# Four rotary rotations on the vector engine, moved ahead of a weight split that stood in front of each

## The chip, the cores and the metric

One core of one Trainium2 chip runs the kernel. The metric is the device time of one execution in microseconds (us), as the median over several executions; lower is better. The engines are called by the profile's names: PE (matrix products and transposes), DVE (vector), ACT (scalar), POOL and SP (which starts the weight transfers).

## The reference

Three layers follow one another on 256 rows of 1024 columns: differential attention with a squared-ReLU network, a chunked mLSTM with another such network, and a hybrid layer that joins retention and latent attention and has a third network. The change concerns the start of the third layer. There the normed rows are multiplied by one wide weight matrix, and the first 2 x 1024 of its columns are the retention's query and key, which are rotated:

```python
rq = rope(rq.reshape(B, S, RET_HEADS, RET_QK_DIM), pos)
rk = rope(rk.reshape(B, S, RET_HEADS, RET_QK_DIM), pos) * (RET_QK_DIM ** -0.5)
...
def rope(x, pos):
    x1, x2 = xf[..., :half], xf[..., half:]
    return concatenate([x1 * cos - x2 * sin, x2 * cos + x1 * sin])
```

Retention then needs the products of rotated queries and keys, for which both have to be transposed.

## The kernel before

**Groups and units.** Each product of activations with weights is a group of 512 output columns, and a group is cut into units of two chunks of 128 weight rows (512 KB; a last unit may have one chunk). SP loads the units in one fixed order into a ring of eight slots (`raw`), each as soon as PE has used the unit eight places before. ACT makes the high part of a unit (`w_hi`, line 1304), DVE the low part by a subtraction (`w_lo`, line 1769), and PE forms three products for each pair of high and low parts (lines 730 to 732), 12 matrix instructions for a unit of two chunks.

**Orders written out by hand.** Every engine has its own program over the same groups. On ACT and DVE, `dense(name, slots)` goes through the units of a group; at unit u it first splits all weights up to unit u + `AHEAD` (6), and then does whatever stands in the slot of that number. I call the unit six places ahead the far one. Nothing on an engine passes anything else in its order.

**The retention's query and key.** Four groups, `rq0`, `rq1`, `rk0` and `rk1`, of four units each, give them. They are followed by `uq0`, `uq1`, `uq2` (a unit of two chunks and one of one chunk each) and by `ukv0` to `ukv3` (one unit each). Behind the last unit of each of the four, ACT copies its two banks with the row norm into `work[:, 0]` (line 1349, two instructions; "the emptying" below). In slot 0 of the group behind it DVE rotates (`ret_rotate`, lines 1877 to 1884): six instructions from `work[:, 0]` into `work[:, 1]`, with `l_work` as scratch. PE transposes the rotated rows, four 128x128 pieces behind unit 2 of that group and four behind unit 3 (`ret_turn`, line 761; for `rk1` these stand behind the last units of `uq1` and `uq2`), and it waits for the rotation there. DVE copies each turned bank to its place (`ret_copy`, line 1795).

The lines of the order that matter here:

```python
def run_group(name, each, slots=None, part=slice(None)):      # every engine
    for n, unit in list(enumerate(groups[name]["units"]))[part]:
        each(unit)
        if slots and n in slots:
            slots[n]()
...
def dense(name, slots=None, part=slice(None), ahead=AHEAD):    # DVE
    run_group(name, lambda u: split_until(u[0] + ahead), slots, part)
...
dense("rq1", {2: lambda: ret_turn("rq0", 0), 3: lambda: ret_turn("rq0", 1)})   # PE
```

`AHEAD_0` is `AHEAD - 1`, so 5. POOL starts two transfers of constants for the retention (`c_decay`, 768 KB, and `c_mask`, 192 KB) shortly before these groups.

Of the kernel before, what the change touches and what calls it, by code (L numbers as in the profile page):

```python
# [30 lines left out]
AHEAD_0 = AHEAD - 1  # L31
# [248 lines left out]
def build(nc, w, out):  # L280
# [5 lines left out]
    with ExitStack() as ctx:  # L286
# [317 lines left out]
        def turn_bank(name):  # L604
            return turn_ps[:, turn[name]["index"] % 2, :]

        def wait_turn(eng, name):

            eng.wait_ge(turn_filled, turn[name]["index"] + 1)
# [28 lines left out]
        def run_group(name, each, slots=None, part=slice(None)):  # L638
# [5 lines that stand above are left out]
# [16 lines left out]
        def _(sp):  # L660
# [38 lines left out]
            for item in stream:  # L699
                if item[0] == "unit":  # L700
                    _, k, src, chunks, ncols = item
                    load(k, src, chunks, ncols)
                    if k < 3:
                        load_x(k + 1)
                    if k == RING - 1:
                        load_small()
                else:
                    _, k, w1, w2, _ = item
                    load_up(w1, k, 0)
                    with sp.Fori(1, FF // HALF) as i:  # L710
                        load_up(w1, k - 4, None, i)
                        load_down(w2, k, None, i)
                    load_down(w2, k + 60, FF // HALF - 1)
# [569 lines left out]
        def _(act):  # L1283
# [28 lines left out]
            def split_turn(name):  # L1312

                wait_turn(act, name)
                for src, hi, _, scale in split_parts(name):
                    if scale is None:
                        act.activation(hi, src, ACT.Copy).then_inc(turn_act, 1)
                    else:
                        act.activation(hi, src, ACT.Copy, scale=scale).then_inc(turn_act, 1)
# [440 lines left out]
        def _(dve):  # L1760
# [11 lines left out]
            def split_until(k):  # L1772
                while split_to[0] <= min(k, total_units - 1):
                    split_unit(split_to[0])
                    split_to[0] += 1

            def dense(name, slots=None, part=slice(None), ahead=AHEAD):
                run_group(name, lambda u: split_until(u[0] + ahead), slots, part)
# [11 lines left out]
            def copy_turn(name, dst, src):  # L1790
                if turn[name]["act_end"] > turn[name]["act"]:
                    dve.wait_ge(turn_act, turn[name]["act_end"])
                else:
                    wait_turn(dve, name)
                dve.tensor_copy(dst, src).then_inc(turn_dve, 1)
# [79 lines left out]
            def rotate(o1, o2, t1, t2, x1, x2, cos, sin):  # L1875

                mark(dve.tensor_tensor(o1, x1, cos, ALU.mult))
                n = mark(dve.tensor_tensor(t1, x2, sin, ALU.mult))
                mark(dve.tensor_tensor(o2, x2, cos, ALU.mult))
                mark(dve.tensor_tensor(t2, x1, sin, ALU.mult))  # L1880
                own(n)
                mark(dve.tensor_tensor(o1, o1, t1, ALU.subtract))
                own()
                return dve.tensor_tensor(o2, o2, t2, ALU.add)

            def spread_to(ap, axis, shape):
                return ap.unsqueeze(axis).to_broadcast([P, *shape])
# [329 lines left out]
            def ret_rotate(name):  # L2217

                n = ("rq0", "rq1", "rk0", "rk1").index(name)
                dve.wait_ge(group_act, groups[name]["act_end"])  # L2220
                if n:
                    wait_turn(dve, ("rq0", "rq1", "rk0")[n - 1] + "b")
                    dve.wait_ge(ret_roped, n)
                src, dst = (work[:, i, :, :].rearrange("p t (h d) -> p t h d", h=2) for i in range(2))
                tmp = [l_work[:, i * HALF:(i + 1) * HALF].rearrange("p (t h d) -> p t h d", t=TT, h=2)
                       for i in range(2)]
                cos, sin = (spread_to(trig[:, i, :, 0:P], 2, [TT, 2, P]) for i in (1, 0))
                rotate(dst[:, :, :, 0:P], dst[:, :, :, P:], tmp[0], tmp[1], src[:, :, :, 0:P], src[:, :, :, P:],
                       cos, sin).then_inc(ret_roped, 1)

            def ret_copy(name, half):
                n = ("rq0", "rq1", "rk0", "rk1").index(name)
                turn_name = f"{name}{'ab'[half]}"
                c = 4 * (n % 2) + 2 * half
                copy_turn(turn_name, (rq_t if n < 2 else rk_t)[:, c:c + 2, :],
                          turn_bank(turn_name).rearrange("p (c s) -> p c s", c=2))
# [116 lines left out]
            dense("rq0", {0: shared_key, 1: lambda: split_turn("lat.0"), 2: lambda: split_turn("lat.2"),  # L2353
                          3: lambda: split_turn("lat.4")})
            for name, before in (("rq1", "rq0"), ("rk0", "rq1"), ("rk1", "rk0")):
                dense(name, {0: lambda before=before: ret_rotate(before), 2: lambda before=before: ret_copy(before, 0),
                             3: lambda before=before: ret_copy(before, 1)})
            dense("uq0", {0: lambda: ret_rotate("rk1")})
            dense("uq1", {1: lambda: ret_copy("rk1", 0)})
            dense("uq2", {1: lambda: ret_copy("rk1", 1)})  # L2360
            for n in range(4):
# [245 lines left out]
```

## Time and profile before

| | |
|---|---|
| median of 3 runs | 1164.61 us (1163.46 to 1165.85) |
| the profiled execution: its own time | 1162.83 us |
| its span, first to last instruction | 1161.0 us |
| PE busy | 1151.7 us, 99% of the span |
| DVE busy | 750.6 us, 65% |
| ACT busy | 623.6 us, 54% |
| POOL busy | 67.9 us, 6% |
| TensorE clock granted | 1.00 of full speed throughout |

PE is filled almost without a gap, so time can only come out of what is left between its instructions, or out of the number of them. The profiled execution took 1.83 us more than its span.

### The profile page before, as it was taken

What the parts mean: (1) busy time and instruction counts of PE and PEld (TensorE: products, weight loads), DVE (VectorE), ACT (ScalarE), POOL (GpSimd) and SP (SyncE); (2) the same over time, 40 slices, a digit from 0 to 9 for tenths busy, and PEclk for the clock granted to TensorE, in tenths of its full rate; (3) what the DMA queues carried; (4) which work ended last, traced back from release to release, by engine and by line L of the source; (5) the groups of instructions that cost most, each with busy time, mean ns of one, the idle gap of its engine ahead of it and who ended that gap; (6) DMA issues with size and microseconds to landing.
All of it is one profiled execution on the core that took longest, in us unless ns stands there. A gap on an engine that the chain in (4) does not pass through costs nothing.

```text
span 1161.0 us, 15868 instructions
## 1 busy us (share of the span) xinstructions
PE 1151.7 (99%) x5704; PEld 958.0 (83%) x5710; DVE 750.6 (65%) x1009; ACT 623.6 (54%) x959; POOL 67.9 (6%) x80
## 2 busy tenths in 40 slices
PE   9999999999999999999999999999999999999998
PEld 6787888888888888888897887788888888888887
DVE  5977656646685766655668779555745666566564
ACT  6687544445568555435456455566654455354444
POOL 3001100000000100000040043000000000000000
PEclk9999999999999999999999999999999999999999
DMA  9543555556555455555566555444565546555542
GB/s 302 191 138 118 172 190 191 189 185 194 164 165 152 160 190 187 191 188 190 174 185 212 164 164 164 135 119 127 174 196 184 185 140 217 182 197 182 196 154 103
DMA packets 95442, 203.44 MB, mean 175 GB/s; under 512 B 7901, under 2 KB 11637, under 8 KB 95392
## 3 DMA queue, kind: packets, MB, share of 16 engines
q1 hardware_dynamic: 94048, 199.68, 53.9%
q0 software_dynamic: 1184, 3.04, 0.9%
q8 instruction: 30, 0.49, 0.2%
q14 instruction: 20, 0.16, 0.0%
q10 hardware_dynamic: 160, 0.07, 0.0%
HBM read 201.70 MB, written 1.06 MB: 175 GB/s over the span
## 4 chain that ended last, share of the span: by engine, by line
PE 97%; DMA 1%; DVE 1%; ACT 0%; SPq 0%; issue 0%; POOL 0%; ACTq 0%
PE pair L730 18%; PE pair L732 18%; PE pair L731 18%; PE pair L846 8%; PE turn_ps L846 8%; PE turn_ps L848 4%; PE pair L848 4%; PE score L730 4%; PE score L732 4%; PE score L731 4%; PE turn_ps L761 4%; DMA x<-in_x 1%; DMA raw<-in_w_in 1%; PE score L1174 0%; PE score L1175 0%; PE score L975 0%
## 5 line engine op out<-in xcount | busy, mean ns | idle before, releaser
L1769 DVE TENSOR_TENSOR w_lo<-raw,w_hi 128x1024 fp32r<-128x1024 f32 (+2 forms) x380 | 455.3, 1224 | 171.9 <-ACT w_hi L1304 170.9
L1304 ACT ACTIVATE w_hi<-raw 128x1024 fp32r<-128x1024 f32 (+2 forms) x380 | 388.8, 1048 | 214.1 <-DMA raw<-in_mlp_w 63.2
L730 PE MATMUL pair<-w_hi,a_both 128*128 128x512 f32 (+3 forms) x528 | 211.5, 401 | 0.0
L732 PE MATMUL pair<-w_hi,a_both 128*128 128x512 f32 (+3 forms) x528 | 203.6, 386 | 0.0
L731 PE MATMUL pair<-w_lo,a_both 128*128 128x512 f32 (+3 forms) x528 | 202.9, 384 | 0.0
L846 PE MATMUL pair<-a_both,w_hi 128*128 128x512 f32 x384 | 142.4, 397 | 0.0
L846 PE MATMUL turn_ps<-a_both,w_hi 128*128 128x512 f32 x384 | 141.0, 395 | 0.0
L732 PEld LDWEIGHTS pair<-w_hi,a_both 128*128 128x128 f32 x528 | 99.1, 188 | 20.1
L730 PEld LDWEIGHTS pair<-w_hi,a_both 128*128 128x128 f32 x528 | 99.3, 188 | 18.8 <-issue 0.7
L731 PEld LDWEIGHTS pair<-w_lo,a_both 128*128 128x128 f32 x528 | 99.5, 188 | 18.2 <-issue 1.0
L848 PE MATMUL turn_ps<-a_both,w_lo 128*128 128x256 f32 x384 | 107.5, 280 | 0.0
L848 PE MATMUL pair<-a_both,w_lo 128*128 128x256 f32 x384 | 107.5, 280 | 0.0
L1815 DVE TENSOR_TENSOR up_sum<-pair,up_low 128x512 f32<-128x512 f32 x24 | 16.6, 691 | 120.7 <-ACT up_low L1368 120.7
L846 PEld LDWEIGHTS pair<-a_both,w_hi 128*128 128x128 f32 x384 | 72.0, 188 | 17.7 <-DVE a_both L1787 0.9
L1368 ACT ACTIVATE up_low<-pair 128x512 f32<-128x512 f32 x24 | 14.3, 595 | 134.6 <-PE turn_ps L848 134.6
L846 PEld LDWEIGHTS turn_ps<-a_both,w_hi 128*128 128x128 f32 x384 | 72.0, 187 | 16.9
L848 PEld LDWEIGHTS pair<-a_both,w_lo 128*128 128x128 f32 x384 | 72.5, 189 | 1.0
L848 PEld LDWEIGHTS turn_ps<-a_both,w_lo 128*128 128x128 f32 x384 | 72.5, 189 | 0.0
L730 PE MATMUL pair<-w_hi,h_hi 128*128 128x512 f32 x168 | 66.1, 393 | 0.0
L730 PE MATMUL score<-w_hi,h_hi 128*128 128x512 f32 x168 | 66.0, 393 | 0.0
L731 PE MATMUL pair<-w_lo,h_hi 128*128 128x512 f32 x168 | 65.7, 391 | 0.0
L731 PE MATMUL score<-w_lo,h_hi 128*128 128x512 f32 x168 | 65.7, 391 | 0.0
(403 smaller groups left out, 1676.7 us busy)
## 6 DMA issues: line engine op xcount, KB each, us to landing
raw<-in_mlp_w SPq DMA_DIRECT2D x128, 512.0 KB, 3.3
raw<-in_w_in SPq DMA_DIRECT2D x64, 512.0 KB, 3.7
raw<-in_w_up SPq DMA_DIRECT2D x32, 512.0 KB, 3.5
raw<-in_w_down SPq DMA_DIRECT2D x32, 512.0 KB, 3.2
raw<-in_attn_w_in SPq DMA_DIRECT2D x24, 512.0 KB, 5.6
raw<-in_mlstm_w_in SPq DMA_DIRECT2D x24, 512.0 KB, 3.8
raw<-in_w_br SPq DMA_DIRECT2D x16, 512.0 KB, 4.6
raw<-in_attn_w_out SPq DMA_DIRECT2D x8, 512.0 KB, 3.7
```

Source lines behind the costliest of these rows:

```text
L730: pe.matmul(o, hi, whi, start=start, stop=False)
L731: pe.matmul(o, hi, wlo, start=False, stop=False)
L732: return pe.matmul(o, lo, whi, start=False, stop=stop)
L761: last = pe.transpose(bank[:, j * P:(j + 1) * P], src, by)
L846: pe.matmul(ups[i][:, b, :], w_hi[:, slot, cols], a_both[:, c, :, :], start=c == 0, stop=False)
L848: last = pe.matmul(ups[i][:, b, S:], w_lo[:, slot, cols], a_hi[:, c, :], start=False, stop=c == DC - 1)
L1304: act.activation(w_hi[:, k % RING, 0:n], raw[:, k % RING, 0:n], ACT.Copy).then_inc(hi_ready, 1)
L1368: act.activation(up_low[:, 2 * i:2 * i + 2, :], ups[i][:, :, S:], ACT.Copy).then_inc(up_copied, 1)
L1769: dve.tensor_tensor(w_lo[:, k % RING, 0:n], raw[:, k % RING, 0:n], w_hi[:, k % RING, 0:n], ALU.subtract).then_inc(lo_ready, 1)
L1815: dve.tensor_tensor(up_sum[:, 2 * i:2 * i + 2, :], ups[i][:, :, 0:S], up_low[:, 2 * i:2 * i + 2, :], ALU.add)\
```

## The change

In each of the four slots 0 in which DVE rotates, the split of the far unit (the one six places ahead) stood in front of the rotation. Now unit 0 of the group splits only up to five places ahead, which is what the group before has done already; the rotation comes first, and the far unit's split follows with the splits of unit 1. For `rq1`, `rk0` and `rk1` the order on DVE changes from "far split, rotate, split, split, copy, split, copy" to "rotate, far split, split, split, copy, split, copy". For `uq0` it changes from "far split, rotate, split" to "rotate, far split, split". No instruction is added or left out, and the programs of the other engines are as they were.

```diff
             for name, before in (("rq1", "rq0"), ("rk0", "rq1"), ("rk1", "rk0")):
-                dense(name, {0: lambda before=before: ret_rotate(before), 2: lambda before=before: ret_copy(before, 0),
-                             3: lambda before=before: ret_copy(before, 1)})
-            dense("uq0", {0: lambda: ret_rotate("rk1")})
+                dense(name, {0: lambda before=before: ret_rotate(before)}, slice(0, 1), AHEAD_0)
+                dense(name, {2: lambda before=before: ret_copy(before, 0), 3: lambda before=before: ret_copy(before, 1)},
+                      slice(1, 4))
+            dense("uq0", {0: lambda: ret_rotate("rk1")}, slice(0, 1), AHEAD_0)
+            dense("uq0", None, slice(1, None))
             dense("uq1", {1: lambda: ret_copy("rk1", 0)})
             dense("uq2", {1: lambda: ret_copy("rk1", 1)})
```

## Rows read from the trace of the kernel before

**Rows 1.** The page: engine, busy us, share of the span, instructions.
```profile
PE 1151.7 (99%) x5704; PEld 958.0 (83%) x5710; DVE 750.6 (65%) x1009; ACT 623.6 (54%) x959; POOL 67.9 (6%) x80
```

**Rows 2.** Waits of PE's weight loads from 629.6 us on: total us, times, longest.
```profile
PEld turn_ps L761 <- DVE work L1884: 1.5, 1, 1.5
PEld turn_ps L761 <- DVE x L1872: 0.5, 1, 0.5
PEld score L1137 <- DVE ret L1795: 0.4, 1, 0.4
```

**Rows 3.** Chain that ended last, 616.9 to 629.6 us: start, us, what.
```profile
616.94 6.43 DMA raw<-in_w_in
...
623.46 1.07 ACT w_hi L1304
...
624.55 1.23 DVE w_lo L1769
625.78 0.60 DVE work L1877
...
628.82 0.70 DVE work L1884
629.53 0.04 issue
629.57 0.66 PE turn_ps L761 x4
```

**Rows 4.** Timeline of PE: start, us, instruction, idle before it and releaser.
```profile
628.14 0.39 PE L732 MATMUL pair<-w_hi,a_both 128*128 128x512 f32 x1
629.57 0.66 PE L761 MATMUL turn_ps<-square,work 128*128 128x128 f32 x4 [1.04 <-DVE work L1884]
629.98 0.47 PE L730 MATMUL pair<-w_hi,a_both 128*128 128x512 f32 x1
...
638.75 0.39 PE L730 MATMUL pair<-w_hi,a_both 128*128 128x512 f32 x1
...
641.24 0.39 PE L732 MATMUL pair<-w_hi,a_both 128*128 128x512 f32 x1
641.47 0.60 PE L761 MATMUL turn_ps<-square,work 128*128 128x128 f32 x4
641.82 0.48 PE L730 MATMUL pair<-w_hi,a_both 128*128 128x512 f32 x1
...
670.32 0.48 PE L730 MATMUL pair<-w_hi,lat_hi 128*128 128x512 f32 x1
```

**Rows 5.** Timeline of DVE: start, us, instruction, idle before it and releaser.
```profile
620.89 0.48 DVE L1787 SCALAR_TENSOR_TENSOR lat_lo<-turn_ps,gains,lat_hi 128x256 fp32r<-128x256 f32 x1 [0.16 <-ACT lat_hi L1319]
624.55 1.23 DVE L1769 TENSOR_TENSOR w_lo<-raw,w_hi 128x1024 fp32r<-128x1024 f32 x1 [3.18 <-ACT w_hi L1304]
...
635.35 1.23 DVE L1769 TENSOR_TENSOR w_lo<-raw,w_hi 128x1024 fp32r<-128x1024 f32 x1 [1.18 <-ACT w_hi L1304]
...
639.62 0.69 DVE L1884 TENSOR_TENSOR work<-work,l_work 128x512 f32<-128x512 f32 x1
```

**Rows 6.** Timeline of ACT: the emptyings of `rq0`, `rq1`, `rk0`, `rk1`.
```profile
620.75 1.26 ACT L1349 ACTIVATE work<-pair,rstd 128x512 f32<-128x512 f32 x2
...
633.10 1.27 ACT L1349 ACTIVATE work<-pair,rstd 128x512 f32<-128x512 f32 x2 [1.83 <-PE pair L732]
...
644.94 1.26 ACT L1349 ACTIVATE work<-pair,rstd 128x512 f32<-128x512 f32 x2 [2.61 <-PE pair L732]
...
656.77 1.27 ACT L1349 ACTIVATE work<-pair,rstd 128x512 f32<-128x512 f32 x2 [2.63 <-PE pair L732]
```

**Rows 7.** Stretches: us, busy us of PE, PEld, DVE, ACT, POOL, clock, DMA share, GB/s.
```profile
628.37:629.57 1.20, 0.16 (x1) 0.00 (x1) 1.17 (x3) 1.06 (x1) 0.00 (x0) 1.00 0.55 203
629.57:640.00 10.43, 10.43 (x50) 8.71 (x51) 9.22 (x12) 4.45 (x6) 0.00 (x0) 1.00 0.53 153
```

**Rows 8.** Tile `raw`, weight transfers of the whole kernel, then of 616 to 632 us.
```profile
DMA to landing us min/median/max: 2.6/3.6/11.4
DMA to landing us min/median/max: 4.3/5.2/6.4
```

**Rows 9.** Timeline of POOL: its transfers of `c_decay` and `c_mask`.
```profile
615.92 0.62 POOL L2553 DMA_DIRECT2D ret_s<-in_c_decay  x1
616.54 0.56 POOL L2554 DMA_DIRECT2D mask<-in_c_mask  x1
```

## The prediction

> **What bounds the kernel now.** I read the page first: PE is busy for 99% of the span and every other engine for 65% or less [rows 1]. DVE's work as such therefore costs nothing; it counts only where PE stands still for it. So the second view is the table of waits, for PE's weight loads, which are the first instructions held when PE has to wait. From 629.6 us on it lists one wait for the rotated rows, `work L1884`, of 1.5 us, and behind it two waits of 0.5 and 0.4 us for other things [rows 2]. There are eight places at which PE needs rotated rows (two turns for each of four rotations) and only one of them waits. That is the whole stake of this change, unless it makes something worse.
>
> The third view is the chain that ended last, around that wait. It runs from a weight transfer started at 616.94 that took 6.43 us, over ACT's split, over DVE's split of the same unit (624.55), over the six instructions of the rotation (625.78 to 629.52) to PE's transposes at 629.57 [rows 3]. The unit is number 2 of `rk0`, six places ahead of unit 0 of `rq1`. The rotation has no use for it; it merely stands behind it. What the rotation does need is the emptying of `rq0`, and that was over at 620.75 + 1.26 = 622.01 [rows 6]. DVE had finished its last earlier piece at 621.37 and then sat idle for 3.18 us until the far unit's high part was there [rows 5].
>
> **The size of the wait.** Two of the turns, lined up on PE's timeline [rows 4]. At the one that waits, 1.84 us pass from the start of the last product before it (628.14) to the start of the first product behind it (629.98). At the corresponding turn of the second rotation it is 641.82 - 641.24 = 0.58 us. The difference is 1.26 us. The idle note in the row says 1.04 and the wait table 1.5; the first counts from the modelled end of the product, the second from the last weight load, so neither is the time lost. 1.26 is what PE's own pace lost, and I take that.
>
> **The change, part by part.** *First rotation.* In the new order DVE reaches it at 621.37 and waits for the emptying until 622.01; with the 0.05 us or so of a handover it starts at 622.06. It takes 629.53 - 625.78 = 3.75 us [rows 3], so it is done at 625.81. PE arrives at its turn one product pace behind 628.14; that pace is 641.47 - 641.24 = 0.23 [rows 4], so at 628.37. The rotation is 2.56 us early, and the 1.26 us are gone.
>
> *First far split.* It ran from 624.55; now it runs behind the rotation, from 625.81 to about 627.04. Its reader is PE at unit 2 of `rk0`, which begins at 638.75 [rows 4], 637.49 with the saving. It has 10.4 us to spare. Cost: nothing.
>
> *The other three rotations.* The second started behind its far split (635.35 + 1.23 = 636.58) and ended at 639.62 + 0.69 = 640.31 [rows 5], while PE got there at 641.47: 1.16 us to spare already. It will now start at the end of its emptying, 633.10 + 1.27 = 634.37 [rows 6], some 2.1 us sooner by the old clock. Nothing is saved by that, since nobody waits. The third and fourth are alike: their emptyings end at 646.20 and 658.04 and none of their turns appears among PE's waits [rows 2, 6]. The fourth is the one whose far unit has the nearest reader, as the units of `uq0` to `uq2` are shorter: the far unit is `ukv0`. Its split would end near 658.04 + 0.05 + 3.75 + 1.23 = 663.07, and PE reads it at 670.32 [rows 4], 669.06 with the saving. It has 6.0 us. Cost: nothing; if that cover were gone, every us of lateness would be one of PE's.
>
> *What else stands behind the moved pieces.* The order on DVE from the next split on is the old one, and the pair of rotation and split takes as long as before, so the following splits and copies start no later. ACT waits for a rotation only ahead of the next emptying (633.10 [rows 6], against 625.81), PE's banks for turns are freed by the copies, whose place is unchanged, and SP waits for PE's use of a unit, never for a DVE split. No wait is added to any queue.
>
> *One rule that speaks against it.* DVE takes its instructions strictly in the order of the program: the row shows it idle for 3.18 us in front of a split, with the finished emptying behind that split unused [rows 5, 6]. The Trainium skill has this as a rule (TensorE: Matmul & The Clock Gate, "Architectural detail: the array is 16x 32x32, not 1x 128x128", on queue depths): ScalarE and VectorE are strict first in, first out, and only TensorE can pull weight loads ahead. The trace agrees. Read against the change, the same rule says that the rotation's wait for the emptying now holds all later splits, where it used to come after one of them; by the margins above this stays a zero in the sum, and it is the second rival below.
>
> **Sum.** 1.26 us off the profiled execution: span 1161.0 to 1159.7, its own time 1162.83 to 1161.57. Does it reach the end? Behind the wait PE runs without a gap (10.43 of 10.43 us busy [rows 7]), and the only waits of other kinds left in the rest of the kernel that are worth naming are 0.5 and 0.4 us long [rows 2]. Both are for work that itself follows PE (a sum into x, a copy of a turned bank), so they move along and do not eat the saving. The granted clock is 1.00 in the waiting stretch and behind it [rows 7], so no clock comes back on top. The median of the runs shown, 1164.61, lies 1.78 above the profiled execution; the same step from it gives 1163.35 us, a change of 0.11%. A measurement of this kernel can tell about 0.2% (2.3 us) from no change, so I expect "no change" as the verdict, with the saving visible in the traces.
>
> **How large the wait is in other executions.** It hangs on one transfer. From its landing (616.94 + 6.43 = 623.37) to the turn 6.20 us pass [rows 3], so PE waits only if the landing is later than 628.37 - 6.20 = 622.17, which is a transfer of over 5.23 us. In this stretch the transfers take 4.3 to 6.4 us with a median of 5.2; over the kernel it is 2.6 to 11.4, median 3.6 [rows 8]. The stretch is crowded because POOL starts 960 KB of constants in it, at 615.92 and 616.54 [rows 9], just ahead of this load. That is part of the program, so the wait should be there in most executions, between 0 and some 1.3 us. With the longest transfer anywhere (11.4) it would be 1.2 + 5.0 = 6.2 us, all of which the new order would save as well; I hold that for rare. So the bounds of the gain are 0 and 6.2, and I take 1.26, the row of the place itself.
>
> **The rivals.**
>
> *Nothing to gain, or given back (0.14).* Either the transfer usually lands before 622.2, as the median of 5.2 us would have it, or the later small wait at the first retention score (0.4 us, for the copy of the last turned bank [rows 2]) grows by what PE gains. The copy stands behind splits that wait for their transfers; should these run at their own pace and not PE's, PE would arrive 1.26 us sooner and wait 1.66 there. Against it: SP starts each transfer when PE has used a unit, so they move too. Time 1164.6.
>
> *Slower (0.06).* The emptying comes late, the rotation sits at the head of DVE's queue, and the splits behind it are starved. It decides at 10.4 us of lateness for the first far unit and 6.0 us for `ukv0`; above that PE waits for the rest. An emptying as late as the longest transfer exceeds the present one (11.4 - 6.4 = 5.0 us) would still fit in both. If it were 10 us late, PE would lose 4.0 us at `ukv0`, giving 1168.6. I see nothing in the rows that would cause that: the emptyings follow PE's last product directly in three of four cases [rows 6].
>
> *More than the forecast (0.10).* The unprofiled executions have a longer transfer here: 7.6 us would make a wait of 2.4 us, and the time 1162.2 or less.
>
> *The forecast (0.70).* 0.5 to 2 us off, 1163.3.
>
> **Range and chances.** The forecast's own band is 1162.6 to 1164.1. The runs shown scatter by 1.2 us to either side of their median, so a new median may be off by about that much; with the rivals at zero and at 2.4 us I put the range at 1161.3 to 1165.8. Faster by over 0.2%: 0.14, of the case of a longer wait and a little of the forecast with favourable scatter. Slower by over 0.2%: 0.06. Within 0.2%: 0.80.
>
> **What the profile of the changed kernel would show.** On DVE, the rotation of `rq0` directly behind the last `lat_lo`, starting at the end of ACT's emptying near 622.0, and the far split behind it near 625.8. In PE's waits, no line for `work L1884` and no idle note at the turn near 628.4; the distance from product to product across it 0.58 us in place of 1.84. In the chain, no transfer from 616.94. Far splits of the other three groups behind their rotations, with PE never waiting for `w_lo`. A span near 1159.7. I would be wrong if PE waited at this turn still (then the rotation is held by the emptying and not by the split), if it waited longer at the first score, or if a wait for `w_lo` came up.

## The result and the profile after

The changed kernel takes 1161.53 us (median of 9 runs, 1160.62 to 1162.16); the kernel before took 1163.46 us in the same comparison (9 runs, 1162.25 to 1165.85). The ratio is 0.9979 with a 95% interval of 0.9969 to 0.9989, so it is faster by 0.21%, between 0.11% and 0.31%. The forecast was 1163.3 us and a gain of 1.26 us; the measured gain is 1.9 us, with an interval from 1.3 to 3.6 us that hardly excludes the forecast by itself. In a later comparison with more runs of the kernel before it is 3.1 us (ratio 0.9975, 0.9964 to 0.9986), which does. The time lies in the stated range, but the chance of 0.80 for "no change" was misplaced. The profiled execution had a span of 1158.8 us and took 1160.62 us.

The place of the change looks as forecast. PE's timeline, then DVE's, then ACT's, around the first turn of `rq0` (start, us, instruction, idle before it):

```profile
627.42 0.40 PE L732 MATMUL pair<-w_hi,a_both 128*128 128x512 f32 x1
627.66 0.60 PE L761 MATMUL turn_ps<-square,work 128*128 128x128 f32 x4
628.01 0.48 PE L730 MATMUL pair<-w_hi,a_both 128*128 128x512 f32 x1
```
```profile
620.16 0.48 DVE L1787 SCALAR_TENSOR_TENSOR lat_lo<-turn_ps,gains,lat_hi 128x256 fp32r<-128x256 f32 x1 [0.17 <-ACT lat_hi L1319]
621.32 0.69 DVE L1877 TENSOR_TENSOR work<-work,trig 128x512 f32<-128x512 f32 x1 [0.67 <-ACT work L1349]
...
624.46 0.69 DVE L1884 TENSOR_TENSOR work<-work,l_work 128x512 f32<-128x512 f32 x1
625.06 2.35 DVE L1769 TENSOR_TENSOR w_lo<-raw,w_hi 128x1024 fp32r<-128x1024 f32 x2
```
```profile
620.03 1.26 ACT L1349 ACTIVATE work<-pair,rstd 128x512 f32<-128x512 f32 x2
623.52 1.06 ACT L1304 ACTIVATE w_hi<-raw 128x1024 fp32r<-128x1024 f32 x1 [2.23 <-DMA raw<-in_w_in]
```

From product to product across the turn it is 628.01 - 627.42 = 0.59 us, against 1.84 in [rows 4]. DVE waits for the emptying (0.67 us) and no longer for a split (3.18 us in [rows 5]); the rotation is done at 625.15, 2.5 us before PE comes. The last row of ACT is the one to remember: the far unit's high part now starts at 623.52 after a transfer of 7.2 us, longer than the 6.43 of [rows 3], and PE never waits for it. The transfer of the far unit (tile `raw`, started at 616.2):

```profile
DMA to landing us min/median/max: 7.2/7.2/7.2
```

The waits of PE's weight loads from 605 us to the end (total, times, longest) have no line for `work L1884` and none for the first retention score, which was 0.4 us in [rows 2]:

```profile
PEld turn_ps L761 <- DVE x L1872: 0.5, 1, 0.5
PEld pair L846 <- DVE a_both L1787: 0.3, 1, 0.3
```

No wait for `w_lo` came up. The span is 2.2 us shorter, and not all of that is the change's. Lining up PE's weight loads of the two traces one by one gives three steps: 0.7 us within the first 12 us of the kernel, 1.25 us at the turn, and 0.2 us at the first retention score. The first step lies in the loading of x, before anything that the change touches, and differs from one execution to the next. For the profiled pair the term of 1.26 us thus came out as 1.25. That the runs show more needed other traces.

### The profile page after: what moved, and what is told of

Same layout as the page of the kernel before. It is cut to its first block, busy times and chain, and to the rows that moved or that the text cites. A ratio compares the mean times of both kernels' runs of the same rounds, so it can differ in the third digit from the quotient of the medians.

```text
span 1158.8 us, 15874 instructions
## 1 busy us (share of the span) xinstructions
PE 1151.4 (99%) x5710; PEld 958.2 (83%) x5710; DVE 751.1 (65%) x1009; ACT 623.5 (54%) x959; POOL 68.0 (6%) x80
## 4 chain that ended last, share of the span: by engine, by line
PE 99%; DMA 0%; ACT 0%; DVE 0%; POOL 0%; issue 0%; SPq 0%; ACTq 0%
PE pair L730 18%; PE pair L732 18%; PE pair L731 18%; PE pair L846 8%; PE turn_ps L846 8%; PE turn_ps L848 4%; PE pair L848 4%; PE score L730 4%; PE score L731 4%; PE score L732 4%; PE turn_ps L761 4%; PE score L1174 0%; PE score L1175 0%; DMA x<-in_x 0%; PE score L975 0%; PE pair L806 0%
```

## The experiments

Each was timed in turn with runs of the kernel before on the same chip, in three batches on three chips: 24 of these runs in the first batch (`e1`, `e2`, `e3`, `after_again`; median 1164.88 us, 1161.98 to 1167.43), 26 in the second (`e5` to `e8`; 1164.34, 1162.04 to 1166.60), 14 in the third (`e4`; 1165.14, 1163.32 to 1167.02). The changed kernel itself was timed in the first batch and in the comparison above. Where a run of the second or third batch is set against it, the difference crosses chips, and the medians of the kernel before lie up to 1.7 us apart (1163.46 to 1165.14). I therefore give a second count beside it, of two differences to the kernel before that are each taken within one batch: the changed kernel is 1.9 or 3.1 us faster than it.

### Which of the four rotations

`e1_first_only` moves only the rotation of `rq0`:

```diff
-            for name, before in (("rq1", "rq0"), ("rk0", "rq1"), ("rk1", "rk0")):
+            dense("rq1", {0: lambda: ret_rotate("rq0")}, slice(0, 1), AHEAD_0)
+            dense("rq1", {2: lambda: ret_copy("rq0", 0), 3: lambda: ret_copy("rq0", 1)}, slice(1, 4))
+            for name, before in (("rk0", "rq1"), ("rk1", "rk0")):
...
```

> Only the rotation of rq0 goes ahead of its far split; the other three stand as before. Theory A (one wait, at the first turn of rq0, is all there is to gain): time as of the changed kernel, 1.3 to 2.0 us under the kernel before, no wait of PE for work L1884, the product distance across the turn 0.58 us. Theory B (the other three rotations, or the copy ahead of the first retention score, bring a part of it): 0.3 to 0.7 us slower than the changed kernel, with the wait of 0.4 us at the first score still there.

`e2_other_three` moves only the others:

```diff
+            dense("rq1", {0: lambda: ret_rotate("rq0"), 2: lambda: ret_copy("rq0", 0), 3: lambda: ret_copy("rq0", 1)})
+            for name, before in (("rk0", "rq1"), ("rk1", "rk0")):
+                dense(name, {0: lambda before=before: ret_rotate(before)}, slice(0, 1), AHEAD_0)
...
+            dense("uq0", {0: lambda: ret_rotate("rk1")}, slice(0, 1), AHEAD_0)
```

> The rotations of rq1, rk0 and rk1 go ahead of their far splits; that of rq0 stays behind it. Theory A: time as of the kernel before, within 0.5 us, with the wait of about 1 us for work L1884 at the first turn. Theory B: 0.3 to 0.7 us faster than the kernel before.

`after_again` is the changed kernel:

> The changed kernel once more, on the chip of these experiments. If the gain is the 1.26 us that the trace of before shows: 1.0 to 1.6 us under before. If unprofiled executions wait longer than the profiled one did: 1.8 us or more, and the executions of before scatter more widely than those of this kernel.

Measured: `e1_first_only` 1161.57 us (ratio 0.9970, 0.9958 to 0.9981), `e2_other_three` 1164.84 us (0.9997, 0.9988 to 1.0007), `after_again` 1161.82 us (0.9975, 0.9964 to 0.9986). Theory A holds: the first rotation brings everything that can be measured, the other three nothing. (One sign of theory B was there too: the trace of `e1_first_only` still has 0.4 us of wait at the first score. It costs too little to show in the time.) The gain on this chip is 1164.88 - 1161.82 = 3.1 us, and the scatter has gone with it: 7 executions of the changed kernel lie between 1161.30 and 1162.11, 24 of the kernel before between 1161.98 and 1167.43. What was removed is something that varies by several us.

The profile of `e2_other_three`, which still has the old order at the first rotation, happened to catch a bad one. Its chain (start, us, what):

```profile
617.36 8.11 DMA raw<-in_w_in
...
625.54 1.07 ACT w_hi L1304
...
626.64 1.22 DVE w_lo L1769
627.87 0.60 DVE work L1877
...
631.66 0.86 PE turn_ps L761 x4
```

The same chain as in [rows 3], with a transfer of 8.11 us in place of 6.43. And PE's timeline behind it:

```profile
628.56 0.39 PE L732 MATMUL pair<-w_hi,a_both 128*128 128x512 f32 x1
631.66 0.86 PE L761 MATMUL turn_ps<-square,work 128*128 128x128 f32 x4 [2.71 <-DVE work L1884]
632.17 0.78 PE L730 MATMUL pair<-w_hi,a_both 128*128 128x512 f32 x1
632.74 0.63 PE L731 MATMUL pair<-w_lo,a_both 128*128 128x512 f32 x1
633.17 0.63 PE L732 MATMUL pair<-w_hi,a_both 128*128 128x512 f32 x1
...
636.84 0.47 PE L730 MATMUL pair<-w_hi,a_both 128*128 128x512 f32 x1
```

From product to product 632.17 - 628.56 = 3.61, which is 3.61 - 0.58 = 3.03 us more than without a wait. Behind it the products stand 0.43 us apart where they stood 0.23 apart before, until 635.3. The stretches of the same trace (us, busy PE, PEld, DVE, ACT, POOL, granted clock, DMA share, GB/s) say why:

```profile
620.00:628.76 8.76, 8.76 (x41) 7.04 (x39) 3.75 (x6) 4.15 (x6) 0.00 (x0) 1.00 0.79 262
632.00:635.20 3.20, 3.20 (x10) 2.63 (x9) 3.20 (x4) 0.00 (x0) 0.00 (x0) 0.50 0.01 3
636.00:660.00 24.00, 24.00 (x115) 19.86 (x114) 17.82 (x24) 9.51 (x12) 0.00 (x0) 1.00 0.48 140
```

TensorE was granted half its clock, 1.2 in place of 2.4 GHz, for some 3.3 us behind the wait. PE's busy share is 100% in the slow stretch; only the clock column and the pace show it. The price is read from the first transpose of the turn to the first product behind the next turn. In the kernel before that is 629.57 [rows 4] to this row of the same trace, 3.63 us:

```profile
633.20 0.47 PE L730 MATMUL pair<-w_hi,a_both 128*128 128x512 f32 x1
```

Here it is 631.66 to 636.84, so 5.18 us: the half clock costs 1.55 us on top of the wait. As 0.10 us of that lies in the transposes and so in the 3.03 above, the wait alone is 2.93 us. The Trainium skill (TensorE: Matmul & The Clock Gate, "Part 1: The HAM clock gate") has it that the full clock is granted for activity and that an idle TensorE falls back to the lower of two levels. The trace agrees: 1.00 up to the wait, 0.50 behind it, and 1.00 again from 636.0 on.

### The kernel before, three more times

> The kernel before, profiled once more. If the profiled execution of before was one with a short transfer: the far unit's transfer from about 617 us takes over 7 us, PE waits 2 us or more for work L1884, and in some of these executions products stand 0.43 us apart behind the turn. If it was typical: 6 to 6.5 us and a wait of 1.0 to 1.4 us.

> The same once more: how long the transfer and the wait are, and whether the clock falls behind it.

> The same once more: how long the transfer and the wait are, and whether the clock falls behind it.

The stretch 631 to 636 us of the first, second and third of them (columns as above; the clock is a mean over the stretch):

```profile
631.00:636.00 5.00, 4.20 (x14) 3.51 (x15) 4.71 (x6) 0.21 (x1) 0.00 (x0) 0.66 0.13 51
```
```profile
631.00:636.00 5.00, 5.00 (x25) 4.15 (x24) 3.82 (x5) 2.61 (x4) 0.00 (x0) 1.00 0.44 139
```
```profile
631.00:636.00 5.00, 5.00 (x18) 4.01 (x19) 3.94 (x4) 0.40 (x1) 0.00 (x0) 0.66 0.12 47
```

Put together with the two traces that have the old order at this place, shortest transfer first. "Total" is what PE takes from the last product before the turn to the first product behind the next turn, over the 3.80 us that it takes without a wait (0.58 to cross the turn, then 3.22). "Clock" is what the part of it from the first transpose on takes over 3.63 us, and "wait" is the rest.

| execution | transfer | wait | clock | total | its time |
|---|---|---|---|---|---|
| `before_look2` | 5.49 | 0.31 | 0 | 0.31 | 1162.86 |
| before, the one shown | 6.43 | 1.26 | 0 | 1.26 | 1162.83 |
| `before_look3` | 7.74 | 2.57 | 1.55 | 4.12 | 1166.41 |
| `e2_other_three` | 8.11 | 2.93 | 1.55 | 4.48 | 1166.93 |
| `before_look1` | 8.63 | 3.45 | 1.55 | 5.00 | 1167.23 |

The threshold worked out in the prediction, a transfer of 5.23 us, fits to 0.06 us: in all five rows the wait is the transfer less 5.17 or 5.18. The part from the first transpose on takes 3.63 us in the first two rows and 5.18 us in the other three, and nothing in between. The mean of the five totals is 3.0 us, near the 3.1 us by which the medians differ. The timed runs show the fall of the clock too: in the first batch, ten runs of the kernel before have a mean granted clock of 0.998 or 0.999 and took 1165.49 to 1167.43 us, and the other fourteen have 1.000 and took 1161.98 to 1164.93 us. (In the other two batches these figures part the runs less cleanly.)

What was untypical is the transfer of the one trace that the prediction had. The seven other traces with the constants early, those of the experiments further down included, had 7.2 and 7.5 us (the changed kernel twice), 7.8 (`e1_first_only`), 7.1 (`e5`), 8.5 (`e6`), 5.8 (`e7`) and 7.0 (`e8`). Of twelve, the one I read was the third shortest.

`before_look2` has one more thing: 0.6 us of wait at another rotation, that of `rk1`, behind the far split of `ukv0`:

```profile
652.59 5.92 DMA raw<-in_w_ukv
...
659.70 0.06 DVE w_lo L1769
...
664.72 0.66 PE turn_ps L761 x4
```

So the fourth rotation is held up too in some executions, by 0.3 to 0.4 us of PE's pace; with `e2_other_three` at a ratio of 0.9997 that is below what can be measured.

### Why the transfer is long

`e3_constants_later` keeps the old order and lets POOL start its two transfers some 17 us later:

```diff
+            pool.wait_ge(group_act, groups["rq1"]["act_end"])
             pool.dma_start(ret_s[:, :, :], w["c_decay"]).then_inc(decay_loaded, 16)
             pool.dma_start(mask[:, :], w["c_mask"]).then_inc(decay_loaded, 16)
```

> The order of the kernel before, but POOL starts its 960 KB of constants only when rq1 is emptied, some 17 us later. If the crowded transfer makes the wait: the far unit's transfer from about 617 us takes under 5.2 us (4 to 5), the wait for work L1884 is gone or under 0.3 us, and the time is that of the changed kernel, 1.3 to 2 us under before. If the transfer is long without the constants too: 6 us, a wait of 1 us or more, no change of time.

Measured: 1161.73 us (0.9974, 0.9965 to 0.9984), 1161.16 to 1162.55, which is the changed kernel's time and scatter without its change. The far unit's transfer, the one started at 616.9, and POOL's timeline:

```profile
DMA to landing us min/median/max: 3.9/3.9/3.9
```
```profile
633.35 0.62 POOL L2554 DMA_DIRECT2D ret_s<-in_c_decay  x1 [17.34 <-ACT work L1349]
633.98 0.56 POOL L2555 DMA_DIRECT2D mask<-in_c_mask  x1
```

3.9 us against 5.5 to 8.6 in twelve traces: the 960 KB that POOL starts at 615.9 and 616.5 [rows 9] make this one transfer long and its length uncertain. PE has no wait for `work L1884` in this trace.

`e4_after_constants_later` does both:

> The changed kernel with POOL's constants 17 us later as well. If order and crowding are two ends of one wait: within 0.3 us of the changed kernel and of the kernel before with the constants later. If the crowded transfers cost something beside this wait: 0.5 us or more faster than either.

Measured: 1162.10 us (0.9973, 0.9964 to 0.9983), 1161.38 to 1162.55. Nothing on top; its far unit took 3.4 us:

```profile
DMA to landing us min/median/max: 3.4/3.4/3.4
```

Order and crowding are two ends of one wait, and either one removes it.

### The wait and the clock by themselves

Here the transfers are out of play: the changed kernel, with n more products like the rotation's second one in front of the first rotation, each with a wait for itself.

```diff
+                if n == 0:
+                    for _ in range(5):          # 8 in the other one
+                        mark(dve.tensor_tensor(tmp[0], src[:, :, :, P:], sin, ALU.mult))
+                        own()
                 rotate(dst[:, :, :, 0:P], dst[:, :, :, P:], tmp[0], tmp[1], src[:, :, :, 0:P], src[:, :, :, P:],
```

> The changed kernel with five more DVE products of the rotation's kind in front of the first rotation (each with a wait for itself, so some 0.72 us), which fill the scratch with what the rotation writes there anyway. They use up the 2.6 us that the rotation has to spare and make PE wait 5 x 0.72 - 2.6 = 1.0 us, whatever the transfers do. Theories A and C alike: 1.0 us slower than the changed kernel, granted clock 1.00 behind the wait, little scatter.

> The same with eight: PE waits 8 x 0.72 - 2.6 = 3.2 us. Theory A: 3.2 us slower than the changed kernel. Theory C: the clock falls to half behind the wait for some 3 us in most executions, 1.3 us more: 4.5 us slower than the changed kernel, and the profile shows products 0.43 us apart behind the turn.

`e7_five_extra` took 1162.97 us (0.9987, 0.9978 to 0.9996), 1.2 to 1.4 over the changed kernel's two medians (0.6 to 1.7 by the second count, as it is 1.4 us faster than the kernel before). The wait in its profile is 630.58 - 628.75 - 0.58 = 1.25 us, and the clock stays at 1.00:

```profile
628.75 0.39 PE L732 MATMUL pair<-w_hi,a_both 128*128 128x512 f32 x1
...
630.58 0.48 PE L730 MATMUL pair<-w_hi,a_both 128*128 128x512 f32 x1
```
```profile
630.17:640.00 9.83, 9.83 (x48) 8.22 (x49) 9.79 (x13) 4.34 (x5) 0.00 (x0) 1.00 0.54 160
```

`e8_eight_extra` took 1167.07 us (1.0025, 1.0016 to 1.0034), 5.3 to 5.5 over the changed kernel (4.7 to 5.8 by the second count). Its profile has a wait of 632.93 - 628.92 - 0.58 = 3.43 us and behind it 4.77 us in place of 3.22 up to the next turn, 1.55 us for the clock, 4.98 in all:

```profile
628.92 0.39 PE L732 MATMUL pair<-w_hi,a_both 128*128 128x512 f32 x1
632.52 0.66 PE L761 MATMUL turn_ps<-square,work 128*128 128x128 f32 x4 [3.21 <-DVE work L1884]
632.93 0.68 PE L730 MATMUL pair<-w_hi,a_both 128*128 128x512 f32 x1
...
637.70 0.47 PE L730 MATMUL pair<-w_hi,a_both 128*128 128x512 f32 x1
```
```profile
633.40:636.40 3.00, 3.00 (x9) 2.32 (x8) 3.00 (x5) 0.00 (x0) 0.00 (x0) 0.50 0.00 1
```

Theory A, by which only the wait counts, gives 3.2 (3.43 with the wait of the trace) and falls by either count. Theory C stands: the 4.98 us of the trace are a little under the first count and within the second.

`e5_two_splits_first` goes the other way from the change, with `AHEAD + 1` where it has `AHEAD_0`:

```diff
-                dense(name, {0: lambda before=before: ret_rotate(before)}, slice(0, 1), AHEAD_0)
+                dense(name, {0: lambda before=before: ret_rotate(before)}, slice(0, 1), AHEAD + 1)
...
-            dense("uq0", {0: lambda: ret_rotate("rk1")}, slice(0, 1), AHEAD_0)
+            dense("uq0", {0: lambda: ret_rotate("rk1")}, slice(0, 1), AHEAD + 1)
```

> The opposite of the change: two far splits (units six and seven ahead) stand in front of each rotation. From the rows of before: the first rotation starts behind a split that can start at 626.8 at the earliest, ends near 631.8, and PE waits some 3.4 us at its first turn; the rotation of rq1 and that of rk1 end some 1.3 and 1.2 us behind PE's arrival, that of rk0 0.5 us ahead of it. Theory A (the wait alone costs): 5 to 7 us slower than the changed kernel. Theory C (a wait of some 3 us also lowers TensorE's granted clock behind it): 1 to 2 us more than the sum of the waits.

Measured: 1169.41 us (1.0048, 1.0032 to 1.0064), 7.6 to 7.9 over the changed kernel (7.0 to 8.1 by the second count). The three turns named in advance wait, and no other:

```profile
PEld turn_ps L761 <- DVE work L1884: 6.7, 3, 3.3
```
```profile
627.92 0.39 PE L732 MATMUL pair<-w_hi,a_both 128*128 128x512 f32 x1
631.23 0.66 PE L761 MATMUL turn_ps<-square,work 128*128 128x128 f32 x4 [2.92 <-DVE work L1884]
631.64 0.48 PE L730 MATMUL pair<-w_hi,a_both 128*128 128x512 f32 x1
...
636.41 0.48 PE L730 MATMUL pair<-w_hi,a_both 128*128 128x512 f32 x1
...
644.46 0.39 PE L732 MATMUL pair<-w_hi,a_both 128*128 128x512 f32 x1
646.13 0.66 PE L761 MATMUL turn_ps<-square,work 128*128 128x128 f32 x4 [1.28 <-DVE work L1884]
646.54 0.48 PE L730 MATMUL pair<-w_hi,a_both 128*128 128x512 f32 x1
```

By PE's pace the waits are 3.72 - 0.58 = 3.14 us, 2.08 - 0.58 = 1.50 us and, for `rk1`, 1.41 us; the clock adds 4.77 - 3.22 = 1.55 us behind the first of them. Behind the other two it stays up:

```profile
646.13:675.00 28.87, 27.68 (x130) 22.61 (x131) 21.03 (x28) 13.50 (x18) 0.00 (x0) 1.00 0.54 163
```

The sum is 7.6 us, which meets the 7.6 to 7.9 measured.

### A step further

The copy of the last turned bank stands behind a far split as the rotations did. `e6_copy_first` is the changed kernel with that put first too:

```diff
-            dense("uq2", {1: lambda: ret_copy("rk1", 1)})
+            dense("uq2", None, slice(0, 1))
+            dense("uq2", {1: lambda: ret_copy("rk1", 1)}, slice(1, 2), AHEAD_0)
```

> The changed kernel, and in uq2 the copy of the last turned bank goes ahead of the far split in the same way. The profiles show a wait of 0 to 0.4 us at the first retention score for this copy: 0 to 0.4 us faster than the changed kernel, no line for that wait, nothing slower.

Measured: 1161.22 us (0.9977, 0.9967 to 0.9988), 0.3 to 0.6 us under the changed kernel's medians, but from another comparison, with an interval that covers the changed kernel's 0.9975 and 0.9979. The wait at the first score is absent from its trace, as it was from that of the changed kernel shown above, while `after_again` has 0.2 us of it. Within their batches the two gain the same, 3.12 us here and 3.06 us for `after_again`. Whether this is a gain stays open.

## Why the prediction was right in its place and wrong in its size

**What bounds the kernel; the one stake.** Right. The first turn of `rq0` is the place, shown by `e1_first_only` and `e2_other_three` from both sides.

**Rotation at 622.06, done at 625.81, 2.56 us early.** Right: 2.5 us early in the trace after. Five extra products of 0.72 us, less this margin, should make PE wait 1.1 us, and it waited 1.25; eight should give 3.3 us, and it was 3.43.

**The far splits cost nothing; no wait for `w_lo`.** Right in every trace of the new order. The slower rival did not come.

**The other three save nothing.** Right for what can be measured; one execution of the kernel before had a wait of 0.6 us in the list at the fourth, 0.3 to 0.4 of PE's pace.

**The small wait at the first score moves along.** Not shown either way: it differs from one execution to the next (0.4, 0.2, none and 0.4 us in four traces of the kernel before, none and 0.2 us in two of the changed kernel). It was never over 0.4 us, so nothing was given back. The other half of that rival, a transfer that usually lands in time, falls too: all twelve transfers with the constants early were longer than 5.23 us.

**The size of the wait, "1.26, the row of the place itself", and "between 0 and some 1.3 us" in most executions.** This is the step that failed. The relation was right (a wait of the transfer less 5.23 us); its input was one draw of a quantity that spans 5.5 to 8.6 us in twelve traces. Where the old order stood, the wait was 0.3 to 3.5 us, and with the clock the loss was 0.3 to 5.0 us. I had the crowding by POOL's transfers in hand [rows 9] and the median of the stretch, 5.2 us [rows 8], but that median mixes five transfers, of which one alone starts right behind the 960 KB. I also had a sign that the profiled execution was a mild one: at 1162.83 us it was faster than all three timed runs (1163.46 to 1165.85), which themselves scattered by 2.4 us. In a kernel that PE fills to 99%, a scatter of that size points to a wait that varies, and the wait for `work L1884` was one whose chain was seen to start with a transfer [rows 3].

The forecast time missed by 1.8 us (1163.35 to 1161.53), and that has two parts. Of these, 0.7 us is the gain, 1.93 in place of 1.26. The other 1.1 us is the base: the median of three runs that I started from, 1164.61, was 1163.46 with nine. The step of 1.78 us from the profiled execution to the median, which I carried over as fixed, was no constant either; with nine runs it is 0.63 us for the kernel before and 0.91 us for the changed one. That the time still fell into the range, 0.2 us inside its lower end, is luck. The chance of 0.80 also leaned on a resolution of 0.2%, and the interval of the comparison reaches only 0.10% to either side.

**"The granted clock is 1.00 in the waiting stretch and behind it, so no clock comes back on top."** True of the trace shown, wrong for executions with a longer wait. With waits of 1.50 us and less the clock stayed up; with 2.57 us and more, in five traces, it fell each time and cost 1.55 us more. Together with the transfer this accounts for the difference: the mean of the five totals is 3.0 us, against 3.1 us between the medians of the first batch.

**The rival "more than the forecast"** (a transfer of 7.6 us, a wait of 2.4 us, chance 0.10) is what happens in five of the twelve traces (7.7 to 8.6 us), and it left out the clock.

## What to carry to other kernels

Before a wait that hangs on a transfer is priced, compare the profiled execution with the timed runs: if it is among the fastest and the runs scatter, the wait in it may be shorter than usual, as it was here, and the scatter belongs to the price. An in-order engine that stands idle for a far prefetch, with finished work for a near reader queued behind it, is worth reordering even if the one trace at hand shows a wait of 1 us only, as the reordering also cuts the long cases off. Behind a gap of PE look at the granted clock and at the pace of the products, not only at the gap: here five gaps of 2.57 to 3.45 us each cost 1.55 us more than themselves.

## What the runs showed of the hardware

The transfer of 512 KB that SP's queue starts at this place took 3.9 and 3.4 us in two traces with the constants moved away (`e3`, `e4`). In twelve traces in which POOL had started 960 KB within the last 1.0 us it took 5.5 to 8.6 us, 7.3 on average: twice as long, and far more uncertain.

The clock of TensorE stayed at 2.4 GHz through gaps of 0.31, 1.25, 1.26, 1.41 and 1.50 us. It was granted at 1.2 GHz behind gaps of 2.57, 2.93, 3.14, 3.43 and 3.45 us; no gap between 1.50 and 2.57 us was seen. The price of one fall was the same in all five traces, 1.55 us (5.18 us in place of 3.63 from the first transpose to the first product behind the next turn). Where the fall came was not the same: in `before_look1` the transposes behind the gap ran slow already, and in `before_look3` three products ran at the full pace behind the gap before the slow ones came. So the first products behind a gap need not show the fall:

```profile
631.41 0.48 PE L730 MATMUL pair<-w_hi,a_both 128*128 128x512 f32 x1
631.72 0.40 PE L731 MATMUL pair<-w_lo,a_both 128*128 128x512 f32 x1
631.95 0.42 PE L732 MATMUL pair<-w_hi,a_both 128*128 128x512 f32 x1
632.18 0.62 PE L730 MATMUL pair<-w_hi,a_both 128*128 128x512 f32 x1
632.60 0.63 PE L731 MATMUL pair<-w_lo,a_both 128*128 128x512 f32 x1
```
